# Reordering the groups of a gate/up chunk: units at places 6, 9 and 12, transposes ahead of the first unit

**Profile.** How to read it: one execution, slowest core, us unless ns; L and a number is a source line. 1 busy time by engine, 2 the same in 40 slices (tenths; PEclk the granted TensorE clock), 3 DMA queues, 4 the chain that set the end, 5 groups by cost and what they waited for, 6 DMA issues and landing times. The chain is left out here.

```text
span 1832.4 us, 29742 instructions
## 1 busy us (share of the span) xinstructions
PE 1813.4 (99%) x10636; PEld 1532.3 (84%) x10636; DVE 1596.4 (87%) x1855; ACT 1026.1 (56%) x1261; POOL 11.0 (1%) x23
## 2 busy tenths in 40 slices
PE   9999999999999999999999999999999999999998
PEld 7888888888888888999998878888888888888886
DVE  5999999999989985788867866799999999999996
ACT  7555555555555655754535665555555555555554
POOL 1000000000000000000000000000000000000000
PEclk9999999999999999999999999999999999999999
DMA  8566665666656668554433558666666666576664
GB/s 297 192 239 236 220 218 206 211 233 238 200 191 214 226 220 270 176 184 141 139 114 107 174 169 267 208 230 228 222 238 217 232 234 223 180 237 199 210 204 160
DMA packets 207853, 380.38 MB, mean 208 GB/s; under 512 B 16016, under 2 KB 35728, under 8 KB 207504
## 3 DMA queue, kind: packets, MB, share of 16 engines
q1 hardware_dynamic: 206768, 377.08, 61.7%
q10 hardware_dynamic: 480, 1.97, 0.3%
q0 software_dynamic: 512, 0.06, 0.0%
HBM read 360.19 MB, written 18.87 MB: 207 GB/s over the span
## 5 line engine op out<-in xcount | busy, mean ns | idle before, releaser
L474 ACT CAST whi<-raw 128x1024 fp32r<-128x1024 f32 (+1 forms) x488 | 502.0, 1042 | 407.6 <-DVE raw L1632 121.5
L483 DVE TENSOR_TENSOR wlo<-raw,whi 128x1024 fp32r<-128x1024 f32 (+1 forms) x488 | 582.2, 1212 | 142.3 <-ACT whi L474 132.2
L474 ACT CAST whi<-deep 128x1024 fp32r<-128x1024 f32 x160 | 168.5, 1053 | 173.7 <-DVE deep L1632 83.0
L483 DVE TENSOR_TENSOR wlo<-deep,whi 128x1024 fp32r<-128x1024 f32 x160 | 194.6, 1217 | 5.0 <-ACT whi L474 2.4
L502 PE MATMUL psA<-whi,xh 128*128 128x512 f32 (+1 forms) x492 | 188.4, 383 | 0.3 <-DVE wlo L483 0.3
L502 PE MATMUL psA<-wlo,xh 128*128 128x512 f32 (+1 forms) x492 | 188.0, 382 | 0.0
L502 PE MATMUL psA<-whi,xl 128*128 128x512 f32 (+1 forms) x492 | 188.0, 382 | 0.0
L502 PE MATMUL psB<-whi,xh 128*128 128x512 f32 x464 | 180.6, 389 | 0.0
L502 PE MATMUL psB<-wlo,xh 128*128 128x512 f32 x464 | 180.5, 389 | 0.0
L502 PE MATMUL psB<-whi,xl 128*128 128x512 f32 x464 | 180.5, 389 | 0.0
L1632 DVE TENSOR_TENSOR deep<-deep 128x512 f32<-128x512 f32 x160 | 106.8, 688 | 2.7
(11 more groups left out here) (525 smaller groups left out, 3981.7 us busy)
## 6 DMA issues: line engine op xcount, KB each, us to landing
raw<-in_ffn_w_down SPq DMA_DIRECT2D x176, 512.0 KB, 4.7
raw<-in_ffn_w_gate SPq DMA_DIRECT2D x116, 512.0 KB, 5.9
deep<-in_ffn_w_up SPq DMA_DIRECT2D x100, 512.0 KB, 5.5
raw<-in_w_in SPq DMA_DIRECT2D x80, 512.0 KB, 3.4
raw<-in_ffn_w_up SPq DMA_DIRECT2D x76, 512.0 KB, 4.7
deep<-in_ffn_w_gate SPq DMA_DIRECT2D x60, 512.0 KB, 3.9
raw<-in_w_out SPq DMA_DIRECT2D x32, 512.0 KB, 4.2
quads_dram<-stage SPq DMA_DIRECT2D x88, 128.0 KB, 4.7
```

The lines of the kernel that those rows point to most:

```text
L474: nc.scalar.copy(whi[:, slot, :, 0:ncol], raw_of(raw_slot(base, n, per, j))[:, :, 0:ncol]).then_inc(hi_ready, 1)
L483: nc.vector.tensor_tensor(wlo[:, slot, :, 0:ncol], raw_of(raw_slot(base, n, per, j))[:, :, 0:ncol], whi[:, slot, :, 0:ncol].bitcast(F32), ...
```

**Starting point.**

- time, median of 3 runs: 1834.26 us (1831.7 to 1835.97)
- the profiled execution's own time: 1834.24 us
- its span: 1832.4 us
- PE busy: 1813.4 us (99%)
- DVE busy: 1596.4 us (87%)
- ACT busy: 1026.1 us (56%)
- DMA: 380.38 MB, mean 208 GB/s
- granted TensorE clock: 0.999

**Reference program.**

```python
D_MODEL, SEQ, D_FF = 2048, 256, 5632

def swiglu(x, w_gate, w_up, w_down):
    return (jax.nn.silu(x @ w_gate) * (x @ w_up)) @ w_down

def reference(x, ...):
    h = x
    h = h + 0.5 * swiglu(rms_norm(h, ffn1_norm), ffn1_w_gate, ffn1_w_up, ffn1_w_down)
    ...  # sparse attention and RWKV time mixing, added to h
    h = h + 0.5 * swiglu(rms_norm(h, ffn2_norm), ffn2_w_gate, ffn2_w_up, ffn2_w_down)
    return rms_norm(h, final_norm)
```

**Change tried.** It changes the order of a chunk, and with it three things that depend on the order: the wait for `act_ready` (the chunk before has been read out of `psB`) stands ahead of the first use of `psB`, which is now a plain up group and no longer a unit; that group starts the accumulation of both halves of `psB`; and `turn_quads` follows the split of g 5, ahead of the first unit's work, where it had followed that unit's `columns_lo`. Which groups are plain and which form units, and all operations, stay as they are.

```diff
-CHUNK = ([("gate", j) for j in (0, 1, 5, 6)] + [("unit", 0), ("gate", 7), ("up", 0), ("unit", 1), ("up", 1), ("up", 5), ("unit", 2)]
+CHUNK = ([("gate", j) for j in (0, 1, 5, 6, 7)] + [("up", 0), ("unit", 0), ("up", 1), ("unit", 1), ("up", 5), ("unit", 2)]
          + [("up", j) for j in (6, 7)])
...
-        def unit_products(base, n, per, g, whole, pair, sums, j, unit, first, last, order=(0, 1, 2)):
+        def unit_products(base, n, per, g, whole, pair, sums, j, unit, first, last, order=(0, 1, 2), open_up=None):
...
-            product(psB[:, 0, :], *token_sums(2), *columns(up, 1), first, False).then_inc(group_used, 1)
+            product(psB[:, 0, :], *token_sums(2), *columns(up, 1), first if open_up is None else open_up, False).then_inc(group_used, 1)
...
                     if begun:
                         columns_lo(f, n, *begun)
-                        if begun[0] == 0:
-                            turn_quads(n - 1)
                         begun = None
...
                     if g == SLOTS - 1:
                         gate_up(n - 1)
+                    if g == SLOTS + 1:
+                        turn_quads(n - 1)
...
-                first_up = next(j for kind, j in CHUNK if kind == "up")
+                up_opened = False
                 for i, (kind, j, g) in enumerate(chunk_items()):
+                    if kind != "gate" and not up_opened:
+                        nc.tensor.wait_ge(act_ready, n + f * FC)
...
-                        project_tokens(psB, xh, xl, base, n, PER, g, j * KT, j == first_up, j == GD - 1, open_half=0)
+                        project_tokens(psB, xh, xl, base, n, PER, g, j * KT, not up_opened, j == GD - 1)
+                        up_opened = True
                     else:
-                        if j == 0:
-                            nc.tensor.wait_ge(act_ready, n + f * FC)
...
-                                      j == 0, j == GATE_UNITS - 1, (0, 2, 1))
+                                      j == 0, j == GATE_UNITS - 1, (0, 2, 1), not up_opened)
```

**Estimate beforehand.** It took DVE's cycle to bound the chunk: 40.9 + 0.9 = 41.8 us, 0.3 us less; over 20 chunks about 6 us, giving 1828 us, range 1821.5 to 1834. PE's 41.5 us was the floor.

**Effect.** About level: a run takes 0.17% more time than it did.

| | before | after |
|---|---|---|
| time, median of 17 runs | 1834.03 us (1831.7 to 1835.97) | 1836.98 us (1835.16 to 1838.75) |
| ratio to before, 95% interval | | 1.0017 [1.0009, 1.0024] |
| the profiled execution's own time | 1834.24 us | 1838.75 us |
| one steady chunk | 42.10 us | 42.16 us |
| DVE's waits in a chunk | 0.32 + 0.39 + 0.52 us | 0.39 + 0.52 + 0.47 us |

The changed kernel is slower by about 3 us, where about 6 us less had been forecast.

A forecast was written before the change was run, and what follows sets the result against it.

The forecast's parts named there:

- PE's and DVE's rates: In the chunks: twelve matmuls take PE 2.72 us; between units PE has 7.5 us of work, DVE 8.0 us.
- The wait at the first unit vanishes: Ahead of the first unit PE gets 5.4 us more, DVE about 3.7 us, so PE's 0.68 us wait should go.
- DVE falls back at each later unit and uses up the gain: At each later unit DVE falls back 0.5 us against PE, using up what was gained ahead of the first.
- The 0.32 us wait for the rounded column sums goes, because the slot behind it comes free earlier, and DVE's own cycle of 41.8 us sets the chunk: DVE's 0.32 us idle, from ACT held behind a plain group's slot, goes; chunk 41.8 us, 0.3 us less.
- DVE's sum of work and short waits sets the pace: DVE's 40.9 us cycle plus its remaining 0.39 and 0.52 us waits for ACT sets the chunk: 41.8 us.
- The other side of the forecast: 0.5 us lost at both later units, first unit's slack lost to full slots: chunk 42.5, kernel 1842 us; slower: 0.13.

**Why the prediction was wrong.**

The cause of the outcome: the change removed PE's wait at the first unit and made a new loop that is as long as the old one. In the new order a run of DVE work without a pause goes from the split of group 7 (the first unit's second group) through all three units to the third unit's `col_lo` (the remainder of its column sums, on which its last 9 matmuls wait), 22.2 us. It cannot begin before PE has finished group 3 of the same chunk, because `whi` and `wlo` have four slots; and PE cannot reach group 3 before that run of the chunk before has released its third unit. PE's 18.7 us, ACT's rounding of group 7 (1.3 us with its start) and DVE's 22.2 us make 42.16 us, against 42.10 us before and 41.5 us that PE alone needs. The old 42.10 us close in the same way in the trace before: PE's 15.3 us from the first unit's wait to the end of group 10, whose slot group 14 needs, 2.7 us of ACT's rounding, and DVE's 24.1 us to the next first unit. Two runs bind the new loop to the place of the work: with the transposes, 1.1 us of DVE's work ahead of group 7, all but left out, the kernel took 1836.57 us, as much as the changed one's 1836.98 within the intervals; with 1.5 us of the column sums left out behind it, inside the loop, it took 1822.45 us (ratio to before 0.9936) and the chunk fell to 41.48 us.

Point by point:

- *PE's and DVE's rates* (12 matmuls in 2.72 us; 8.0 us of DVE work against 7.5 us of PE work from unit to unit): right. After the change one `col_lo` starts 8.0 us behind the other (242.18, 250.14, 258.17 us), and with the loop's DVE part cut PE ran its chunk in 41.48 us.
- *The wait at the first unit vanishes:* right; no wait of that unit is left in the trace.
- *DVE falls back at each later unit and uses up the gain:* right, and it shows as 0.59 us of waiting at the third unit.
- *The 0.32 us wait for the rounded column sums goes, because the slot behind it comes free earlier, and DVE's own cycle of 41.8 us sets the chunk:* this step failed. The 0.32 us did go. But I asked for the slot only at the place of the old wait, and summed DVE's other idle times as if they were fixed. The same limit of four slots came back in another place, ahead of group 7, as 0.47 us, a wait that the sum has at nothing. DVE's idle time in a chunk rose from 1.23 to 1.38 us, and where 0.3 us less a chunk was forecast, a steady chunk of the trace is 0.06 us longer (42.16 against 42.10 us).
- *DVE's sum of work and short waits sets the pace:* wrong as a picture, since the waits take up whatever the loop leaves. With the transposes all but left out, the wait ahead of group 7 grew from 0.47 to 1.49 us and the chunk stayed at 42.14 us. With the transposes put back behind the first unit, into the new loop, the same work took 1860.18 us; with the old order and the transposes alone moved ahead of the first unit, into the old loop, 1856.92 us. Neither of these two adds an operation. Each half of the change costs over 20 us alone, and the change is their near cancellation.
- *The other side of the forecast* named full slots, and was right in kind; its 42.5 us a chunk and 1842 us were too much, since the chunk is only 42.16 us.

My first account after the fact was wrong in part too. I took the loop to run through the silu. With DVE's `turned_lo` (the remainder of the transposed activations) moved out of that stretch the kernel took 1834.25 us (ratio to before 1.0003), and with ACT's `turned_hi` (their rounding) moved as well 1835.12 us (0.9999), where 1824 had been expected: the chunk went to 42.03 and 41.98 us only, since the shorter loop that skips the silu stood just behind.

The medians are 3 us apart, the spans of the two traced executions 4.5 us (1832.4 and 1836.9 us; the one after is the slowest of its 17). Of the 4.5, 2.8 lie between the first chunks and the start of the down projections: about 1.4 us at the two entries to the down projection, where PE's wait for the last silu grew from 0.3 to 1.0 us, the rest in the chunks, the first ones of each half above all. Another 1.6 us is one wait at the border to the token mixing (1.00 and 2.63 us), which also differs between other kernels with the same code there. That the medians' 3 us are these 2.8 us is likely, but not shown. A fifth slot, which the loop calls for, wasn't tried: the part of the slots in the loop is read from the wait and from the program, and no run tests it by itself.

The Trainium skill, page "Perfetto Trace Analysis", section "Identifying the Most-Contended Engine", says that the busy time of matmuls is no good measure of how near a kernel is to its limit, and asks for the share of the peak operations and for the busy share of the weight loads in its place. On matmul time this trace agrees: with 0.68 us lost in a chunk (42.16 against 41.48) PE still shows 41.98 of 42.16 us busy. The weight loads show 34.20 us there, 81%, and 34.36 of 41.48 us, 83%, in the run with part of the column sums left out. The section "Optimization Strategy" of the same page of the Trainium skill says that a gap that repeats on the engine that should be saturated can mean too few buffers for the next tile. Here the repeating gap that names a slot is on DVE (0.47 us ahead of group 7 in a steady chunk), while PE's own (0.59 us) names `col_lo`; no run here added a buffer.

**What to carry to other kernels.**

When two engines are level to a few per cent, don't add up an engine's work and its waits: follow from each wait to what released it until the chain comes back to where it began, and sum that loop, buffer slots included. Do it again for the order after the change, above all asking which instruction each group of a moved block now has to wait for before its slot is free. The same microsecond of work a chunk costs nothing outside the loop (1836.98 us with the transposes there, 1836.57 us without) and over 20 us inside it (1860.18 us).

**What the runs showed of the hardware that was not expected.**

At the border to the token mixing PE waits once for DVE's last addition: 1.00 us in the trace before, 2.63 after, and 1.3 to 2.7 in kernels that have the same code there. In the trace before, the eight stores that SyncE's queue issues ahead of the next weights took 3.73 us to issue, after the change 5.51 us. One profile a kernel is too few to put such a difference down to the change.
